# Raw x transposed ahead of all projections; q, k and v projected without the row factor, normed operands remade behind them

**Trace summary.** The page is one execution under the profiler, slowest core; times in us unless marked ns, Lnnn a source line. Parts: engine busy times, 40 slices in busy tenths (PEclk is TensorE's granted clock), DMA queues, the critical chain, the costliest instruction groups (busy, mean ns, idle before and its releaser), DMA issues.

```text
span 1636.3 us, 22600 instructions
## 1 busy us (share of the span) xinstructions
PE 1243.7 (76%) x9374; PEld 845.6 (52%) x9374; DVE 574.3 (35%) x970; ACT 372.9 (23%) x516; POOL 15.3 (1%) x49
## 2 busy tenths in 40 slices
PE   4999999999999999875755755755756756647644
PEld 4888888888888888742422422422422423314321
DVE  6447767677676655400200200201102002002004
ACT  4343444434444335310100100100100100000100
POOL 0000000000001000000000000000000000000000
PEclk9999999999999999997978977978987878889877
DMA  6565555555556577899999999999999999999994
GB/s 229 196 189 155 169 166 169 167 157 178 155 180 180 188 269 271 334 395 424 427 427 424 429 425 428 427 424 428 425 426 427 425 427 427 425 427 425 427 427 192
DMA packets 150208, 527.25 MB, mean 322 GB/s; under 512 B 11137, under 2 KB 76945, under 8 KB 116497
## 3 DMA queue, kind: packets, MB, share of 16 engines
q1 hardware_dynamic: 145136, 524.09, 81.5%
q10 hardware_dynamic: 5024, 2.49, 0.5%
HBM read 524.46 MB, written 2.10 MB: 322 GB/s over the span
## 4 chain that ended last, share of the span: by engine, by line
PE 52%; DMA 44%; DVE 2%; issue 1%; SPq 0%; ACT 0%; DVEq 0%; ACTq 0%
DMA wslot<-in_w 44%; PE pair L897 12%; PE pair L899 12%; PE pair L898 12%; PE pair L1164 7%; PE pair L1184 2%; PE four L1136 1%; PE four L1196 1%; PE four L979 1%; DMA norm_g<-in_mix_norm_g 1%; SPq L508 0%; PE four L949 0%; PE four L983 0%; PE four L967 0%; PE four L873 0%
## 5 line engine op out<-in xcount | busy, mean ns | idle before, releaser
L1164 PE MATMUL pair<-wslot,gates 128*32 128x256 f32 x4096 | 322.4, 484 | 260.6 <-DMA wslot<-in_w 260.6
L1164 PEld LDWEIGHTS pair<-wslot,gates 128*32 128x32 f32 x4096 | 175.4, 138 | 412.3 <-issue 373.0
L1286 DVE TENSOR_TENSOR w_lo<-wslot,w_hi 128x2048 fp32r<-128x2048 f32 x108 | 246.4, 2288 | 69.0 <-ACT w_hi L630 68.2
L897 PE MATMUL pair<-w_hi,act_hi 128*128 128x512 f32 x672 | 267.4, 398 | 0.0
L899 PE MATMUL pair<-w_hi,act_lo 128*128 128x512 f32 x672 | 262.6, 391 | 0.0
L898 PE MATMUL pair<-w_lo,act_hi 128*128 128x512 f32 x672 | 262.2, 390 | 0.0
L630 ACT ACTIVATE w_hi<-wslot 128x2048 fp32r<-128x2048 f32 x108 | 206.5, 1913 | 171.5 <-DMA wslot<-in_w_in 85.4
L1592 DVE SCALAR_TENSOR_TENSOR qa<-qa,pair 128x128 f32<-128x128 f32 x32 | 9.2, 288 | 612.2 <-ACT qa L825 612.2
L1184 PE MATMUL pair<-wslot,qa 128*32 128x512 f32 x1024 | 123.3, 611 | 34.0 <-ACT qa L827 19.3
L897 PEld LDWEIGHTS pair<-w_hi,act_hi 128*128 128x128 f32 x672 | 126.7, 189 | 27.2 <-issue 2.7
L899 PEld LDWEIGHTS pair<-w_hi,act_lo 128*128 128x128 f32 x672 | 126.6, 188 | 27.3
(11 more groups left out here) (213 smaller groups left out, 828.1 us busy)
## 6 DMA issues: line engine op xcount, KB each, us to landing
wslot<-in_w SPq DMA_DIRECT2D x192, 2048.0 KB, 32.2
wslot<-in_w_in SPq DMA_DIRECT2D x44, 1024.0 KB, 5.0
wslot<-in_w_in SPq DMA_DIRECT2D x128, 256.0 KB, 3.6
wslot<-in_w_out SPq DMA_DIRECT2D x16, 1024.0 KB, 5.0
wslot<-in_w_br_attn SPq DMA_DIRECT2D x8, 1024.0 KB, 5.0
wslot<-in_w_br_hgrn SPq DMA_DIRECT2D x8, 1024.0 KB, 5.0
resid<-in_x SPq DMA_DIRECT2D x4, 1024.0 KB, 7.6
result<-resid SPq DMA_DIRECT2D x4, 512.0 KB, 2.8
```

The lines of the kernel that those rows point to most:

```text
L897: nc.tensor.matmul(dst[:, b, :], xh, wh, start=(k == first), stop=False)
L1164: last = nc.tensor.matmul(hp[c * SL:(c + 1) * SL, 0:2 * P], xg[:, kk, q * SL:(q + 1) * SL], wslot[:, at:other + 1:other - at, k * CH + c * ...
L1286: nc.vector.tensor_tensor(w_lo[u % UNITS][:, :, :], w_raw[:, u % UNITS], w_hi[u % UNITS][:, :, :].bitcast(F32), ALU.subtract)\
```

**Timings so far.**

| what | value |
|---|---|
| median of 3 runs | 1638.66 us |
| the profiled execution: its own time, its span | 1638.18 us, 1636.3 us |
| TensorE matmuls busy | 1243.7 us (76%) |
| weight loads of TensorE busy | 845.6 us (52%) |
| VectorE busy | 574.3 us (35%) |
| ScalarE busy | 372.9 us (23%) |
| mean granted TensorE clock | 0.907 |
| chain that ended last, by engine | PE 52%, DMA 44%, DVE 2%, issue 1% |
| `split_lo` of a weight unit (VectorE, L1286) | 108 times, 2288 ns each |
| `split_hi` of a weight unit (ScalarE, L630) | 108 times, 1913 ns each |
| projection matmul (L897) | 672 times, 398 ns each, overlapping |

**Computes.**

```python
def rmsnorm(x, g):
    x32 = x.astype(jnp.float32)
    y = x32 * lax.rsqrt(jnp.mean(x32 * x32, axis=-1, keepdims=True) + EPS)
    return (y * g.astype(jnp.float32)).astype(x.dtype)
...
        xn = rmsnorm(h, mix_norm_g[l])
        proj = xn @ w_in[l]
        q_a, k_a, v_a, q_h, f_h, i_h, og_h, gate_logits = jnp.split(proj, splits, axis=-1)
        o_a = sliding_window_sink_attention(q_a, k_a, v_a, attn_sinks[l])
        o_h = hgrn2_recurrence(q_h, f_h, i_h, lb_table[l])
...
        merged = (gates[:, :, 0] * y_a + gates[:, :, 1] * y_h).astype(h.dtype)
        h = h + merged @ w_out[l]
        hn = rmsnorm(h, moe_norm_g[l])
        h = h + hierarchical_moe(hn, w_router_group[l], ...)
    return rmsnorm(h, final_norm_g)
```

**Modification.** x is loaded by four groups of 512 columns (all 256 rows) in place of two row blocks, behind the identity. The broadcast load of the norm weight (`norm_g`, 1 MB) is gone; its 2048 values come as 16 rows of 128 and are transposed once into `gT`, one column for each k. The raw x is transposed by TensorE, all 32 tiles ahead of the first projection, into PSUM places of which no two groups but the first and last share a bank, and `raw_hi` and `raw_lo` (in the space of `gates`) are split from it with the norm weight as a scale per partition, one k at a time. The first weight unit is loaded and split in halves. The mean squares follow on ScalarE behind the splits of the first four units; the rows of queries, keys and values get the row factor when PSUM is evicted (for the queries together with the factor 1/8). For the heads, the operands with the row factor are remade in chunks 1 and 2: two matmuls of a matrix of ones with a diagonal of the factors spread them over the partitions, VectorE adds `raw_hi` and `raw_lo`, multiplies by the factors, ScalarE makes `act_hi` and VectorE `act_lo`, in four groups.

```diff
--- before.py
+++ after.py
@@ -177,7 +177,10 @@
         act_hi = another_name("act_hi", [P, KD, T], act_at)
         act_lo = another_name("act_lo", [P, KD, T], resid_at)
         w_raw = wslot[:, 0:UNITS, :].rearrange("p u (a k n) -> p u a k n", a=2, k=KU)[:, :, 0]
+        raw_at = nc.sbuf_base
         gates = sb("gates", [P, TB, 2 * D])
+        raw_hi = another_name("raw_hi", [P, KD, T], raw_at)
+        raw_lo = another_name("raw_lo", [P, KD, T], raw_at + KD * T * 4)
         norm_g = sb("norm_g", [P, D])
         qa_at = nc.sbuf_base
         qa = sb("qa", [P, TB, W_ATT])
...
@@ -257,6 +260,11 @@
 
         lev = norm_g[:, 0:LEVELS * P].rearrange("p (l t) -> p l t", l=LEVELS)
         diag = norm_g[:, LEVELS * P:(LEVELS + 1) * P].rearrange("p (b t) -> p b t", b=TB)
+        gT = norm_g[:, 0:KD]
+        g_rows = norm_g[0:KD, P:2 * P]
+        row_factor = norm_g[:, 2 * P:4 * P].rearrange("p (b t) -> p b t", b=TB)
+        scaled = [oT[:, 4 * n:4 * n + 4, :] for n in range(2)]
+
         def level_pair(size):
 
             n = T // (2 * size)
...
@@ -274,9 +282,30 @@
         bank_t = four[:, 2, :]
         bank_o = four[:, 3, :]
         square_scratch = bank_o
+        factors = bank_o[:, 0:T]
+        raw_bank = [levp[:, 0:4, :], levp[:, 4:8, :], pair[0][:, :, :].rearrange("p b n -> p (b n)").rearrange("p (k t) -> p k t", k=4),
+                    levp[:, 0:4, :]]
+
+        def raw_place(k):
+
+            return raw_bank[k // 4][:, k % 4, :]
 
...
@@ -464,18 +492,24 @@
 
         @block.sync
         def _(sp):
-            for b in range(TB):
-                sp.dma_start(resid[:, b, :], x[0, b * P:(b + 1) * P, :]).then_inc(x_in[b], 16)
-            sp.dma_start(norm_g[:, :], mix_norm_g[0:1, :].to_broadcast([P, D])).then_inc(g_in, 16)
+            x_cols = x[0].rearrange("(b p) n -> p b n", p=P)
+            half = KU // 2
             sp.dma_start(cst[:, 0:P], consts[:, 0:P]).then_inc(id_in, 16)
 
+            for g in range(4):
+                sp.dma_start(resid[:, :, g * CH:(g + 1) * CH], x_cols[:, :, g * CH:(g + 1) * CH]).then_inc(xg_in[g], 16)
             for n in range(N_PRO):
                 c, part = divmod(n, CU)
+                if n == 0:
+                    for h, there in enumerate((first_in, unit_in[0])):
+                        sp.dma_start(w_raw[:, 0, h * half:(h + 1) * half], w_in_k[:, h * half:(h + 1) * half, 0:CH])\
+                            .then_inc(there, 16)
+                    continue
                 if n >= UNITS:
                     sp.wait_ge(unit_used, n - UNITS + 1)
                 sp.dma_start(w_raw[:, n % UNITS], w_in_k[:, part * KU:(part + 1) * KU, c * CH:(c + 1) * CH])\
                     .then_inc(unit_in[n % UNITS], 16)
-                if n == 1:
+                if n == UNITS - 1:
                     sp.dma_start(cst[:, P:], consts[:, P:]).then_inc(c_in, 16)
 
             with sp.Fori(0, HEADS) as i:
...
@@ -629,38 +663,59 @@
                 act.wait_ge(unit_in[u % UNITS], there)
                 nc.scalar.activation(w_hi[u % UNITS][:, :, :], w_raw[:, u % UNITS], ACT.Copy).then_inc(hi_ready, 1)
 
+            act.dma_start(g_rows, mix_norm_g[0].rearrange("(k p) -> k p", p=P)).then_inc(g_in, 16)
             act.dma_start(sinks[:, :], attn_sinks[0:1, :].to_broadcast([P, 2 * HEADS])).then_inc(c_in, 16)
             act.dma_start(hnorm[:, :], hgrn_norm_g[0:1, :].to_broadcast([P, HW])).then_inc(c_in, 16)
             for r in range(2):
                 act.dma_start(lbrow[0:HEADS, r, :], hgrn_lb_logits[r].rearrange("(h c) -> h c", h=HEADS))\
                     .then_inc(lb_in, 16)
-            act.wait_ge(x_in[0], 16)
-            mean_square(0, actT[:, 0:KS, :].rearrange("p a b -> p (a b)"), resid[:, 0, :], D, 0).then_inc(ms_done, 1)
-
-            split_hi(0, 16)
-            for g in range(4):
-                if g == 2:
-                    split_hi(1, 16)
-                act.wait_ge(tp_ready, g + 1)
-                nc.scalar.activation(act_hi[:, 4 * g:4 * g + 4, :],
-                                     levp[:, 4 * (g % 2):4 * (g % 2) + 4, :], ACT.Copy).then_inc(tp_copied, 1)
+            act.wait_ge(gT_ready, 1)
+            nc.scalar.activation(gT, pair[1][:, 0, 0:KD], ACT.Copy).then_inc(gT_copied, 1)
+
+            def raw_split_hi(g):
+
+                act.wait_ge(xT_ready, g + 1)
+                act.wait_ge(gT_copied, 1)
+                for k in range(4 * g, 4 * g + 4):
+                    nc.scalar.activation(raw_hi[:, k, :], raw_place(k), ACT.Copy, scale=gT[:, k:k + 1]).then_inc(raw_hi_ready, 1)
+            half = KU // 2
+            raw_split_hi(0)
+            act.wait_ge(first_in, 16)
+            nc.scalar.activation(w_hi[0][:, 0:half], w_raw[:, 0, 0:half], ACT.Copy).then_inc(first_hi, 1)
+            act.wait_ge(unit_in[0], 16)
+            nc.scalar.activation(w_hi[0][:, half:KU], w_raw[:, 0, half:KU], ACT.Copy).then_inc(hi_ready, 1)
+            for n in range(1, UNITS):
+                raw_split_hi(n)
+                split_hi(n, 16)
+            for b in range(TB):
+                mean_square(b, actT[:, b * KS:(b + 1) * KS, :].rearrange("p a b -> p (a b)"), resid[:, b, :], D, 0).then_inc(ms_done, 1)
+
+            def x_split_hi(g):
+
+                act.wait_ge(scaled_ready, g + 1)
+                nc.scalar.activation(act_hi[:, 4 * g:4 * g + 4, :], scaled[g % 2], ACT.Copy).then_inc(xh_ready, 1)
 
             act.wait_ge(lb_rows, 2)
             nc.scalar.activation(lbrow[0:HEADS, :, :], lbrow[0:HEADS, :, :], ACT.Exp).then_inc(lb_e, 1)
 
-            for n in range(2, N_PRO + 3):
-                if n % CU == 2 and n > 2:
+            for n in range(UNITS, N_PRO + 3):
+                if n % CU == 2:
                     c = n // CU - 1
                     act.wait_ge(unit_used, c * CU + CU)
-                    dst = qa[:, :, c * CH:(c + 1) * CH] if c < 2 else kv[:, :, :]
-                    nc.scalar.activation(dst, pair[(c + 1) % 2][:, :, :], ACT.Copy, scale=DH ** -0.5 if c < 2 else 1.0)\
-                        .then_inc(pair1_act if c != 1 else pair0_act, 1)
-                if n == CU + 2:
+                    act.wait_ge(xs_ready, 2)
+                    for b in range(TB):
+                        dst = qa[:, b, c * CH:(c + 1) * CH] if c < 2 else kv[:, b, :]
+                        at = (2 if c < 2 else 0) + b
+                        ins = nc.scalar.activation(dst, pair[(c + 1) % 2][:, b, :], ACT.Copy, scale=stat[:, at:at + 1])
+                    ins.then_inc(pair1_act if c != 1 else pair0_act, 1)
+                if n == 2 * CU:
                     act.wait_ge(lb_t, 1)
                     nc.scalar.activation(lbT[:, :, :], flat4[:, 0:2 * HEADS].rearrange("p (a h) -> p a h", a=2), ACT.Copy)\
                         .then_inc(lb_done, 1)
                 if n < N_PRO + 2:
                     split_hi(n, 16 * (n // UNITS + 1) if n < N_PRO else unit_loaded(0, n - N_PRO))
+                    if n > CU + 2 and n % 2 == 1:
+                        x_split_hi((n - CU - 3) // 2)
 
             def o_split_hi(g):
 
...
@@ -860,22 +915,26 @@
             for ahead in (oh13_ready, oy_ready, gathered, swT_ready, ghT_ready, qkT_ready, oT_ready, score_ready,
                           ho_ready, level_mm, mT_ready, hidT_ready):
                 pe.sem_inc(ahead, ONE)
-            def transpose_rows(src, first):
-
-                for g in range(4):
-                    if g % 2 == 0:
-                        pe.wait_ge(xn_ready, TB * (g // 2 + 1))
-                    if first + g >= 2:
-                        pe.wait_ge(xl_ready, first + g - 1)
-                    for k in range(4):
-                        for b in range(TB):
-                            kk = 4 * g + k
-                            last = nc.tensor.transpose(levp[:, 4 * (g % 2) + k, b * P:(b + 1) * P],
-                                                       src[:, b, kk * P:(kk + 1) * P], ident)
-                    last.then_inc(tp_ready, 1)
-
             pe.wait_ge(id_in, 16)
-            transpose_rows(gates, 0)
+            pe.wait_ge(g_in, 16)
+            nc.tensor.transpose(pair[1][:, 0, 0:KD], g_rows, ident[0:KD, 0:KD]).then_inc(gT_ready, 1)
+
+            def transpose_x(g):
+                pe.wait_ge(xg_in[g], 16)
+                if g == 3:
+                    pe.wait_ge(raw_ready, 1)
+                for k in range(4 * g, 4 * g + 4):
+                    for b in range(TB):
+                        last = nc.tensor.transpose(raw_place(k)[:, b * P:(b + 1) * P], resid[:, b, k * P:(k + 1) * P], ident)
+                last.then_inc(xT_ready, 1)
+
+            for g in range(4):
+                transpose_x(g)
+
+            def raw_parts(k, b):
+                t = slice(b * P, (b + 1) * P)
+                return raw_hi[:, k, t], raw_lo[:, k, t]
+
             def x_parts(k, b):
                 t = slice(b * P, (b + 1) * P)
                 return act_hi[:, k, t], act_lo[:, k, t]
...
@@ -902,18 +961,31 @@
 
```

(125 more changed lines are left out.)

**Forecast.** TensorE was taken as the bound once it has work, mostly waiting before the first projection. 1638.7 less 11.5 for the earlier start, plus 1.0 for factor matmuls and half clock, gave 1628.2 us, range 1623.5 to 1633.0.

**Effect.** Run time went down by 0.62%.

The changed kernel takes 1628.62 us (median of 4 runs, 1628.20 to 1630.14) against 1638.79 us for the kernel before: 10.2 us less, a ratio of 0.9938 with a 95% interval of 0.9925 to 0.9952. The profiled execution took 1628.64 us with a span of 1626.7 us, 9.6 us less than before.

What follows compares the result with a forecast made beforehand.

Steps and rivals of the forecast that it cites:

- The end follows the first projection matmul: From 26.4 us past 650 us matmuls leave no gap and free slots for expert loads, so moving the first projection moves the end.
- The missing megabyte: Ahead of the first projection: the norm weight's megabyte leaves the path, with mean square, Newton steps and normed writes; no separate size.
- Start near 15 us, 11.5 us gained: First projection matmul starts at 15 us in place of 26.5, taken between 13 and 17, gaining 11.5 us.
- The lower bound: Start near 13 us if transposes follow x's groups as they land, then wait for the first half weight unit and two splits.
- The upper bound: Start near 17 us if transposes, 7.9 us in all, can begin only when all of x is there, at 9.1.
- Half clock at the first projections: First projections ran at half clock before; an earlier start may meet the same or a little more, charged 0.5 us.
- 11 matmuls in 3.8 us: The forecast's reading of the first projections' pace in the kernel before, given as evidence that they ran at half clock.
- Two factor matmuls, about 0.5 us: Matmuls that the change adds on TensorE, charged as about 0.5 us given back.
- The remade operands hide: 14.6 us of added VectorE passes cost nothing: two weight units need 8.2 us of VectorE out of 10.9.
- the other case: Weight splits held back in chunks 1 and 2 and first head; 14.6 us reach TensorE, about 1643 us; slower chance 0.03.

**Why the prediction was right.**

The prediction was 1628.2 us, and 1628.6 was measured. Its main mechanism, an earlier first projection that moves the end, holds. That the total came so near is luck: the start was 0.9 us short of the forecast, the clock 2.3 us better than charged, and two losses of 2.0 us together stood in no term.

- **The end follows the first projection matmul.** The forecast said that TensorE leaves no gap behind it and that the expert loads are released by slots which matmuls free, so an earlier start moves the end. Shown. The first projection went from 26.5 to 15.8 us, the last projection matmul from 680.4 to 669.0, and from the first expert matmul to the end it was 938.4 us before and 938.7 behind the change. Where single changes put the start off by 3.2, 6.3 and 2.9 us, the time rose by 4.0, 6.3 and 3.4 (by the ratios to the kernel before on the same chip, 3.4, 5.7 and 2.8), and the fastest run of each was slower than the slowest of the changed kernel.
- **Main cause: the row factor no longer stands ahead of the projections.** The first transpose starts at 5.75 us, as the first quarter of x is there, where it waited for the normed x until 17.2. With only the mean squares, Newton steps and factor diagonals put back ahead of the splits of raw x, the first projection started at 22.1 us and the kernel took 1635.0 us: some six us more (6.3 by the medians, 5.7 by the ratios to the kernel before). It is the largest part that the runs isolate, but not a share of the 10.2 us: the first weight unit whole cost 4.0 and the megabyte kept 3.4, and the three make 13.7, so they overlap. The four normed writes, 4.9 us on VectorE in the kernel before, were not put back alone.
- **The missing megabyte counts by its place in the load queue.** Loaded again between x and the first weights, for nobody to read, it put the landing of the first half weight unit off from 13.4 to 16.2 us and the time to 1632.0.
- **Start near 15 us, 11.5 us gained.** It was 15.8, 10.6 gained. The forecast took 15 from between two bounds, 13 and 17, and no row led to that point. The lower bound, a start that follows the first half weight unit and its splits, is the limit now, but its figure was too early: 13.4 landed, 1.06 for the high part, 1.22 for the low, and the matmul at 15.8. With that unit loaded and split whole the start moved to 19.0 us and the time to 1632.6. The upper bound, 32 transposes behind a complete x, came out at 17.1 us when x was loaded by row blocks, but from two misses that cancel: x was complete at 11.1 us and not 9.1, and the transposes took 5.7 us and not 7.9. The time was then 1628.1, so the loads by column groups, which the diff also brings, have no effect on the end that these runs resolve. The Trainium skill (DMA: Bandwidth & Descriptors, section Bandwidth) advises loads of 1 MiB and more for a high share of the peak rate. Here the 1 MB unit cut into halves was 3.4 to 4.0 us faster than the whole one: the first piece landed 1.3 us earlier and its splits were 1.9 us shorter. What counts at this place is when the first usable piece is ready, and the measurement decides.
- **Half clock at the first projections, "the same or a little more".** This step missed: 0.5 us was charged, and 1.8 us were gained. The stretch vanished: from the first to the 24th projection matmul it took 5.3 us, at a granted clock of 1.00, and 7.1 us before, where the clock was 0.51 at first. The forecast's 11 matmuls in 3.8 us were also a misreading: two of them are the last transposes, so nine projections took that time. In the traces the granted clock was 0.50 at the first projections after TensorE had stood for 3.8, 4.0, 4.7 and, ahead of some last transposes, 8.1 us; it stayed at 1.00 after waits of 1.3 and 0.2 us. The kernel before, with stands of 1.2 and 2.2 us and short bursts between, had it too, so the last wait alone does not decide. The Trainium skill (TensorE: Matmul & The Clock Gate, section HAM oscillation — how this bites in real kernels) says that idle stretches between bursts bring the lower clock back; the traces agree in direction. With the first unit whole and the last eight transposes done three times over to fill the stand, 3.8 us of it were left and the half clock came, so the cause was not isolated.
- **Two factor matmuls, about 0.5 us.** They cost 0.45 us, as forecast. A further cost of 0.5 us had not been named: between the first and second weight unit TensorE starts its next matmul 0.68 us after the last, and the one behind it 0.30 later, where 0.23 is the pace, since the second unit's low part is not ready.
- **A loss that the sum did not have.** The 32 gather matmuls ahead of the first expert, 665 us behind the first projection, took 6.8 us, not 5.2. The group begins at a granted clock of 0.50 in both kernels; before, the clock was back at 1.00 for the last 2 us, and in the changed kernel only for the last 0.6. In eight profiled executions the group took 5.2 to 6.8 us, in no order that follows what was changed at the kernel's start. Each kernel has one trace, so whether this 1.5 us belongs to the kernel or to the execution stays open.
- **The remade operands hide.** The forecast set 8.2 us of VectorE against 10.9 us of two weight units, and named the other case, all 14.6 us on TensorE's path, as the way to a slower kernel. TensorE waits for nothing between 22 and 669 us in the changed kernel. With the addition done three times over, 9.8 us of VectorE more, the kernel took 1629.0 us and the last projection matmul started at the same 669.0.

The account in the profiled executions: 10.6 from the start, 0.8 more by the last projection (1.8 from the clock, less 0.5 at the second unit and 0.45 for the factors), 1.5 lost in the gather matmuls and 0.3 behind them, which is the 9.6 us by which the spans differ. The prediction had 10.5: 0.9 more from the start, 0.5 lost where the clock gave 1.8, and nothing for the second unit and the gather matmuls.

**What to carry to other kernels.**

Where one engine is busy from its first product to the end, time the chain ahead of that product, and take off it all that can be applied to the result later: here a row factor that commutes with the product, at the price of vector work in a place with room. Then look at what has become the last to arrive, here the first weights, and give it the load queue early and in pieces as small as its first use; a load that nobody waits for still delayed those behind it. A gain read at the start should be followed through later stages in the trace: here 32 matmuls elsewhere differed by 1.5 us between two traces, a seventh of the gain.

**What the runs showed of the hardware.**

- The transposes ran at two paces, 0.21 and 0.11 us from start to start. In the changed kernel all four groups of eight ran at the slow one, 1.97 us each; with x by row blocks the third group took 1.04 us, and in the run with repeated transposes 24 in a row took 2.78 us. The page's clock column reads 1.00 for both, but the traces have no clock record before 12.0 to 19.9 us: in the kernel before the first record (1.00) comes at 19.9 us, with x by row blocks at 14.1, and the pace changes from slow to fast at these very times. Ahead of the first record that 1.00 is no measurement, and the pace of the instructions tells more.
- Half clock at the first projections cost 1.5 to 2.8 us by the 24th matmul: from the first to it 5.3 us without, 6.8 to 7.1 in the kernel before and three others, 8.1 where the first unit was whole.
- x loaded by two row blocks was complete at 11.1 us in the changed kernel, and at 9.1 in the kernel before, where the blocks were first in the queue and 423 GB/s ran between 4 and 6 us. With the identity ahead in the queue and the norm weight's rows loaded beside it, it was 329 GB/s in that stretch, and 107 with the column groups. The reason was not tried.
